# Weight ring freed of the output maps and the block matrix, weight casts begun beside the sums, kept weights stored over two tiles

### Which function is being tuned?

```python
def hybrid_layer(x, ...):
    h = rms_norm(x, norm1_g)
    proj = h @ w_in                      # 1024 -> 4608, split into u_a, v_a, x_b, g_a, g_b
    y_a = gmlp_mixer(u_a, v_a, ...)      # gelu(u) * (W_s layer_norm(gelu(v)) + b), blocks of 128
    y_b = s5_mixer(x_b, ...)             # 32 groups of 16 channels, 64 complex states each:
                                         # a scan over the whole sequence, + d * x, gelu, GLU
    merged = sigmoid(g_a) * (y_a @ w_branch_a) + sigmoid(g_b) * (y_b @ w_branch_b)
    x = x + merged @ w_out
    h2 = rms_norm(x, norm2_g)
    x = x + (silu(h2 @ w_ffn_gate) * (h2 @ w_ffn_up)) @ w_ffn_down
    return x
# then a final rms_norm over x
```

### What does the change do?

The ring no longer holds Om, its scratch and the stored block matrix: these go to the activation buffer, to hTb and to the space O_off, and a part of MR is computed by GpSimd (`far_steps`). The order of the ring's slots is set by `RING_ORDER`. GpSimd issues the casts of wB, v0 and v1 at steps 10 to 12; the output powers come behind the norms of tile 0, ahead of f0. A part of the `S`, `U`, all `xB` and all `KT` units move from `STEP` to `FIRST_ORDER`. `convert`, which wrote four down weights from w_f to w_d, is gone: each weight is cast in tile 0 (ten of them again in tile 1) and kept from the tile that `KEPT` names. The blocks of x_prev are staged in another order, with U_prev in two buffers. The rest of the diff does the same renumbering in the other engines' programs.

```diff
 
-LATE = tuple(("u", fc) for fc in range(6)) + (("mA", 1), ("wo", 1), ("d", 1, 1), ("d", 1, 2))
+KEPT = {("mA", 1): 1, ("wo", 1): 1, ("u", 0): 1, ("u", 1): 1, ("u", 2): 1, ("u", 3): 1, ("u", 4): 1, ("u", 5): 1, ("d", 1, 1): 1,
+        ("d", 1, 2): 1}
+RING_ORDER = (0, 3, 1, 2, 4)
 R_AFTER = (3, 7, 11, 15)
 Y_AFTER = (9, 13, 17, 21)
 
     5: (("U", 0), ("U", 1)),
     6: (("U", 2), ("U", 3)),
     8: (("MR", 0),),
-    9: (("MR", 1),),
-    10: (("bias", 0),),
-    12: (("S", 0), ("U", 4), ("S", 1), ("U", 5)),
-    13: (("S", 2), ("U", 6), ("S", 3), ("U", 7)),
-    14: (("S", 4), ("U", 8), ("S", 5), ("U", 9), ("KT", 0), ("KT", 1)),
-    15: (("S", 6), ("U", 10), ("S", 7), ("U", 11), ("KT", 2), ("KT", 3)),
-    16: (("S", 8), ("S", 9), ("KT", 4), ("KT", 5)),
-    17: (("S", 10), ("S", 11), ("KT", 6), ("KT", 7), ("U", 12), ("U", 13)),
-    18: (("S", 12), ("U", 14), ("S", 13), ("U", 15)),
-    19: (("xB", 0), ("S", 14), ("xB", 1), ("S", 15), ("xB", 2), ("xB", 3)),
+    10: (("MR", 1),),
+    11: (("U", 4), ("U", 5)),
+    12: (("U", 6), ("U", 7), ("bias", 0)),
+    14: (("S", 0), ("U", 8), ("S", 1), ("U", 9)),
+    15: (("S", 2), ("U", 10), ("S", 3), ("U", 11)),
+    16: (("S", 4), ("S", 5)),
 }
-FIRST_ORDER = (("v", 0), ("v", 1), ("sw", 0), ("v", 2), ("R", 0), ("f", 0), ("v", 3), ("R", 1), ("f", 1), ("R", 2), ("f", 2),
-               ("R", 3), ("f", 3), ("Y", 0), ("f", 4), ("Y", 1), ("sp", 0), ("f", 5), ("Y", 2), ("sp", 1), ("Y", 3),
+FIRST_ORDER = (("n", 0), ("n", 1), ("n", 2), ("n", 3), ("S", 6), ("S", 7),
+               ("U", 12), ("U", 13), ("U", 14), ("U", 15), ("xB", 0), ("xB", 1), ("xB", 2), ("xB", 3),
+               ("S", 8), ("S", 9), ("v", 0), ("S", 10), ("S", 11), ("v", 1), ("S", 12), ("S", 13), ("S", 14), ("S", 15),
+               ("sw", 0), ("KT", 0), ("KT", 1), ("KT", 2), ("KT", 3), ("f", 0), ("v", 2), ("R", 0),
+               ("KT", 4), ("KT", 5), ("KT", 6), ("KT", 7), ("v", 3), ("f", 1), ("R", 1), ("f", 2), ("R", 2),
+               ("f", 3), ("R", 3), ("Y", 0), ("f", 4), ("Y", 1), ("sp", 0), ("f", 5), ("Y", 2), ("sp", 1), ("Y", 3),
                ("sp", 2), ("sp", 3))
 OUT_FIRST = (("wo", 0), ("wo", 1), ("wo", 2), ("n", 0), ("wo", 3), ("n", 1), ("xB", 0), ("n", 2), ("n", 3))
 OUT_ORDER = (("xB", 0), ("wo", 0), ("wo", 1), ("wo", 2), ("n", 0), ("wo", 3), ("n", 1), ("v", 0), ("n", 2), ("v", 1),
...
 
     AL = Alloc(arena, ring_off)
     MR = [AL.get([32, 128], F32) for _ in range(2)]
-    tm4 = AL.get([32 * 4, 16], F32).rearrange("p (g s) h -> p g s h", s=4)
+    tm2 = AL.get([32 * 2, 16], F32).rearrange("p (g s) h -> p g s h", s=2)
+    Z1 = AL.get([32, 16], F32)
+    Z2 = AL.get([32, 16], F32)
     tm = Alloc(arena, ring_off + 32768).get([32, 16], F32)
-    Om = Alloc(arena, ring_off).get([32, 144], F32)
-    AL = Alloc(arena, ring_off + 18432)
-    tmo = AL.get([16, 64], F32)
-    a1, a2 = AL.get([32 * 8], F32), AL.get([32 * 8], F32)
-    kst = Alloc(arena, ring_off + 24576).get([32, 128], BF16)
+    tmp2 = Alloc(arena, scr_off).get([32 * 2, 16], F32).rearrange("p (g s) h -> p g s h", s=2)
+    Om = [Alloc(arena, act_off + 8192 * i).get([16, 128], F32) for i in range(2)]
+    kst = Alloc(arena, hTb_off).get([32, 128], BF16)
 
     AL = Alloc(arena, act_off + 16 * 1024)
     X1 = AL.get([32, 16], F32)
     X2 = AL.get([32, 16], F32)
...
 
-        return 1 if what in LATE else 0
+        return KEPT.get(what, 0)
 
     def converted(key):
 
-        what = what_of(key)
-        return key[1] == 0 and (what[0] != "d" or what in LATE) or key[1] == 1 and what in LATE
+        return key[1] <= kept_in(what_of(key))
 
     def kept_from(key):
 
-        return converted(key) and key[1] == kept_in(what_of(key))
+        return key[1] == kept_in(what_of(key))
+
+    def ring_slot(n):
+
+        return n if n < 3 else RING_ORDER[(n - 3) % NRING]
+
+    def occupant(n):
+
+        if n < 3 or n in (4, 7):
+            return None
+        return 0 if n == 3 else n - 4 if n < 7 else n - NRING
 
     def refill(engine, key):
 
-
-        n = load_no[key]
-        if n >= NRING:
-            s_free, v_free = used_by[n - NRING]
+        before = occupant(load_no[key])
+        if before is not None:
+            s_free, v_free = used_by[before]
             engine.wait_ge(s_free, v_free)
-            last = key_of[n - NRING]
+            last = key_of[before]
...
 
-            if n >= 8:
-                sync.wait_ge(A_psq, n - 7)
-                sync.wait_ge(E_T, n - 7)
+            sync.wait_ge(A_psq, n + 1)
+            sync.wait_ge(E_T, n + 1)
 
         def load_prev(n):
-            staged_free(n)
-            sync.dma_start(out=xb2[:, n // 4 % 2, n % 4, :],
-                           in_=x_prev[n * 128:(n + 1) * 128, :]).then_inc(L_x[n // 4 % 2][n % 4], 16)
+            if n >= 28:
+                staged_free(n - 4)
+            elif n >= 8:
+                staged_free(n - 8)
+            sync.dma_start(out=xb2[:, stage(n), n % 4, :],
+                           in_=x_prev[n * 128:(n + 1) * 128, :]).then_inc(L_x[stage(n)][n % 4], 16)
 
         def store(tt, b):
...
         sync.dma_start(out=g1b, in_=norm1_g.partition_broadcast(128)).then_inc(L_gb, 16)
+
         def chunks_in(i, U):
 
             sync.wait_ge(*copied(i))
             if i == 0:
-                sync.wait_ge(E_kt, 8)
+                sync.wait_ge(E_sw, 2)
+                sync.wait_ge(S_k, 16)
+                sync.wait_ge(P_mr, 1)
             sync.dma_start(out=U.rearrange("p g c -> p (g c)"),
                            in_=xt_d[i % 2].rearrange("s (h q) j c -> (s h) (q j c)", q=8)).then_inc(L_u[i % 2], 16)
 
...
+        def direct_zeros():
 
             sync.wait_ge(P_set, 6)
             sync.dma_start(out=k_dt[:, :, 0:128],
                            in_=zero_bf[0:16, :].unsqueeze(1).to_broadcast([16, 32, 128])).then_inc(S_k, 16)
+
+        def direct_out():
+
...
-        for n in range(8, NBLK):
+        for n in range(8, 28):
             load_prev(n)
         for b in range(4):
             load_x(0, b)
-        sync.wait_ge(P_om, 2)
-        sync.dma_start(out=g2b, in_=norm2_g.partition_broadcast(128)).then_inc(L_g2, 16)
         keep("wB")
-        direct_out()
-        chunks_in(0, U_own(0))
-        direct_in()
+        direct_zeros()
+        for n in range(28, NBLK):
+            load_prev(n)
         keep("v", 0)
         keep("v", 1)
         for b in range(4):
             load_x(1, b)
+        chunks_in(0, U_own(0))
         sync.wait_ge(V_s, s_prev(NUNIT, 0))
         sync.dma_start(out=gfb, in_=norm_f_g.partition_broadcast(128)).then_inc(L_gb2, 16)
-        for h in range(6):
+        keep("f", 0)
+        keep("f", 1)
+        direct_out()
+        direct_in()
+        sync.dma_start(out=g2b, in_=norm2_g.partition_broadcast(128)).then_inc(L_g2, 16)
+        for h in range(2, 6):
             keep("f", h)
         rows_to_columns(1)
         for h in range(2):
             load(1, "v", h)
         keep("glu")
+        to_keep = []
+
+        def take(tt, *what):
+
+            before = list(to_keep)
+            del to_keep[:]
+            if tt > kept_in(what):
+                load(tt, *what)
+            elif tt == kept_in(what):
+                to_keep.append(what)
+            for w in before:
+                keep(*w)
+
         for tt in range(NTILES):
             if tt:
                 for h in range(6):
-                    load(tt, "f", h)
+                    take(tt, "f", h)
...
-            def take(tt, *what):
-                if tt > 1 or tt == 1 and what not in LATE:
-                    load(tt, *what)
-                elif tt == kept_in(what) and what[0] != "u":
-                    keep(*what)
-
...
 
-        def convert(*keys):
-            for key in keys:
-                s = SLOT_NO[key]
-                size = SLOTS[s][1]
-                g.dma_start(out=w_d[s, :, 0:size], in_=w_f[s, :, 0:size]).then_inc(C[s], 16)
-
...
+        def far_steps(pair, last):
+
+            m = MR[1][:, :, 64 + 32 * pair:96 + 32 * pair].rearrange("p g (s h) -> p g s h", h=16)
+            r = 4 + 2 * pair
+            x1, x2 = (x.unsqueeze(2).to_broadcast([128, 32, 2, 16]) for x in (X1, X2))
+            ar, ai = (p[:, r:r + 2, :].rearrange("p s g -> p g s").unsqueeze(3).to_broadcast([128, 32, 2, 16])
+                      for p in (Pr, Pi_))
+            if not last:
+                count(g.tensor_tensor(out=tmp2, in0=x1, in1=ar, op=ALU.mult))
+                count(g.tensor_tensor(out=m, in0=x2, in1=ai, op=ALU.mult))
                 g.wait_ge(P_gen, n_gen)
-                count(g.tensor_tensor(out=Pc[:, :, k + 1:k + 1 + w], in0=m1, in1=m2, op=ALU.subtract))
+            else:
+                count(g.tensor_tensor(out=m, in0=m, in1=tmp2, op=ALU.add))
                 g.wait_ge(P_gen, n_gen)
-                count(g.tensor_tensor(out=m1, in0=xr, in1=yi, op=ALU.mult))
-                count(g.tensor_tensor(out=m2, in0=xi, in1=yr, op=ALU.mult))
-                g.wait_ge(P_gen, n_gen)
```

(215 more changed lines are left out.)

106 lines of the change are left out of this document (53 added, 53 removed).

### Where does the old version spend its time?

One profiled execution on the slowest core, in us unless ns is written; L12 is line 12 of the kernel. 1 busy time (PEld: TensorE's weight loads), 2 busy tenths in 40 slices (PEclk: granted clock), 3 DMA queues, 4 the chain that ended last, 5 costly groups with the idle time before them and its releaser, 6 DMA issues.

```text
span 2106.3 us, 33146 instructions; the slowest of 8 cores (2087.5 to 2106.3 us)
## 1 busy us (share of the span) xinstructions
PE 1944.7 (92%) x10694; PEld 941.7 (45%) x10694; DVE 1066.1 (51%) x1939; ACT 653.8 (31%) x1122; POOL 221.2 (11%) x415
## 2 busy tenths in 40 slices
PE   6796564879999999999999999999999999999998
PEld 4563231334444444444444444444444444444443
DVE  6844481436263825473556536562647174725412
ACT  6774322111324214321433232413241234213211
POOL 3363101100011001000110001000010011000000
PEclk9898886989999999999999999999999999999999
DMA  9853984698688686535664465545744564454333
GB/s 271 170 143 61 210 213 82 157 199 204 207 224 223 194 242 209 203 121 180 220 200 150 154 222 174 180 147 184 237 154 136 190 235 163 138 181 179 134 127 129
DMA packets 113750, 376.54 MB, mean 179 GB/s; under 512 B 42416, under 2 KB 59184, under 8 KB 82224
## 3 DMA queue, kind: packets, MB, share of 16 engines
q1 hardware_dynamic: 104880, 328.53, 46.6%
q0 software_dynamic: 6336, 42.21, 12.9%
q10 hardware_dynamic: 2368, 3.67, 0.6%
HBM read 355.24 MB, written 57.93 MB: 196 GB/s over the span
## 4 chain that ended last, share of the span: by engine, by line
PE 79%; DMA 11%; ACT 3%; issue 3%; DVE 1%; POOL 1%; SPq 1%; ACTq 0%; DVEq 0%; POOLq 0%
PE ps L1111 26%; PE ps L1098 15%; PE ps L1335 14%; PE ps L1295 5%; PE ps L1269 5%; DMA arena<-w_f 4%; DMA arena<-x_prev 3%; DMA xt_d<-arena 3%; PE ps L1040 3%; PE ps L1032 2%; PE ps L1276 2%; ACT arena L1355 1%; PE ps L1088 1%; PE ps L1146 1%; PE ps L1323 1%
## 5 line engine op out<-in xcount | busy, mean ns | idle before, releaser
L1111 PE MATMUL ps<-arena 128*128 128x512 bf16 (+2 forms) x2848 | 627.7, 381 | 15.0 <-DMA arena<-w_f 12.0
L1111 PEld LDWEIGHTS ps<-arena 128*128 128x128 bf16 x2848 | 276.1, 99 | 341.8 <-issue 28.9
L1098 PE MATMUL ps<-arena 128*128 128x512 bf16 x1536 | 344.4, 383 | 15.7 <-DVE arena L1867 12.2
L1335 PE MATMUL ps<-arena 128*128 128x512 bf16 x1320 | 286.2, 379 | 0.0
L1098 PEld LDWEIGHTS ps<-arena 128*128 128x128 bf16 x1536 | 149.4, 99 | 194.8 <-issue 26.1
L1594 ACT ACTIVATE arena<-ps 128x512 f32<-128x512 f32 x176 | 104.4, 597 | 417.3 <-PE ps L1111 397.1
L1355 ACT ACTIVATE arena<-arena 128x1024 bf16<-128x1024 f32 (+1 forms) x164 | 169.7, 1035 | 192.4 <-DVE arena L1998 137.3
L2068 DVE TENSOR_TENSOR arena<-arena,ps 128x512 bf16<-128x512 f32 x176 | 119.6, 685 | 195.1 <-PE ps L1111 182.2
L1335 PEld LDWEIGHTS ps<-arena 128*128 128x128 bf16 x1320 | 128.7, 98 | 154.1
L822 POOL TENSOR_TENSOR arena<-arena 128x1 f32<-128x1 f32 x128 | 45.2, 353 | 1428.0 <-ACT arena L1355 1168.3
L2077 DVE TENSOR_TENSOR arena<-arena,ps 128x512 f32<-128x512 f32 x64 | 39.9, 682 | 264.4 <-PE ps L1335 260.1
(11 more groups left out here) (169 smaller groups left out, 1979.0 us busy)
## 6 DMA issues: line engine op xcount, KB each, us to landing
arena<-w_d SPq DMA_DIRECT2D x184, 1024.0 KB, 6.4
arena<-w_f POOLq DMA_DIRECT2D x32, 1024.0 KB, 16.3
w_d<-arena SPq DMA_DIRECT2D x24, 1024.0 KB, 10.5
arena<-w_d SPq DMA_DIRECT2D x34, 512.0 KB, 5.2
arena<-x_prev SPq DMA_DIRECT2D x32, 512.0 KB, 15.2
arena<-x_own SPq DMA_DIRECT2D x32, 512.0 KB, 6.2
out<-arena SPq DMA_DIRECT2D x32, 512.0 KB, 3.0
arena<-w_d SPq DMA_DIRECT2D x14, 768.0 KB, 6.1
```

The source lines that it names most:

```text
L1098: t = pe.matmul(bank(key), w[:, k, i * 128:(i + 1) * 128], hTa[:, k, :], start=(k == 0), stop=(k == 7))
L1111: t = pe.matmul(bank(key)[:, t0:t1], w[:, k, ff * 128:(ff + 1) * 128], hTb[:, k, t0:t1], start=(k == 0), stop=(k == 7))
L1335: t = pe.matmul(bank(("d", tt, h, b)), act[:, f, b * 128:(b + 1) * 128], w[:, fi, :], start=(f == 0), stop=(f == NF - 1))
```

### How long did it take before?

| what | value |
|---|---|
| median time of 3 runs | 2104.95 us (2100.34 to 2106.38) |
| profiled execution, its own time | 2107.91 us |
| its span, slowest core (core 0) | 2106.3 us |
| spans of the eight cores | 2087.5 to 2106.3 us |
| TensorE busy (PE) | 1944.7 us, 92% |
| VectorE busy (DVE) | 1066.1 us, 51% |
| ScalarE busy (ACT) | 653.8 us, 31% |
| GpSimd busy (POOL) | 221.2 us, 11% |
| bytes moved by DMA | 376.54 MB, mean 179 GB/s |

### What happened to the run time?

The edit cost 0.75% of the run time.

The changed kernel took 2117.73 us (median of 5 runs, 2115.89 to 2125.14) against 2103.6 us (5 runs, 2100.34 to 2106.38): ratio 1.0075, 95% interval 1.0052 to 1.0098. It is slower by about 16 us, where 42 us less were forecast. All ratios here are of undisturbed runs alone, so they need not equal the quotient of two medians. Its profiled execution took 2117.73 us, with a span of 2116.1 us on core 0. TensorE's busy time is the same (1944.3 us against 1944.7 us), so what changed is where it waits, and early on its clock.

The account below looks back on a forecast made before the run. Up to about 450 us transfers hold TensorE back; behind that it is nearly always busy. Terms 15 + 35 - 8 = 42 us off 2105 gave 2063 us, range 2035 to 2088.

Parts of the forecast that it names:

- 35 of 55.9 us: Store of rows to xt_d (27.51 us) and weight cast (28.35 us) in the chain of waits: 35 us taken as removed.
- half of the summing matmuls: Half of the summing matmuls move behind the preliminary pass, covering the norm, the store of the rows and its return.
- 15 of the 32.4 us back: TensorE's preliminary-pass wait for x_prev blocks: 15 of 32.4 us won by dropping four down-weight conversions inside DRAM.
- The idle DMA stretch: DMA engines only 0.20 busy from 150 to 200 us; v casts start inside this stretch instead of behind it.
- About 8 us against: Cost of GpSimd's output powers before f casts, and four down weights cast and stored in tile 0: about 8 us.
- The way to a slower kernel that the forecast named: Late f casts and block matrix, plus tile 0 down casts, lose 55 us against 50 gained: 2110 us; slower: chance 0.05.

### Why was the prediction wrong?

The forecast was 42 us less than 2105 us; the change cost about 16 us (ratio 1.0075, and 1.0067 when it was measured again). Some words first: the sums and the swaps are the matmuls that make the state at the start of a core's own rows, the KT matmuls build the block matrix, and the f, v, glu, gate and down matmuls are those of the layer's weights. Times of a first or last matmul are medians of the eight cores.

**Main cause of the slowdown.** On VectorE the change also swaps two calls at the end of the sums: `start_state()` now stands before `v_norm(0, 0)`. The start of the state has to wait until TensorE has done the swaps, from 191 to 195 us, and then takes 10 us; only then does the norm free the buffer of the gelu, and only the gelu frees the PSUM bank that the KT matmuls need. TensorE waits there 12.5 to 12.9 us on every core. With those two lines put back and everything else of the change kept, the kernel stood at 0.9965 of the kernel before (0.9936 to 0.9995), against 1.0067 (1.005 to 1.0084) with them swapped: the edit is worth 1 - 0.9965 / 1.0067 = 1.0%, about 21 us (the two intervals leave 0.5 to 1.5%), more than the whole loss. The prediction never spoke of these lines. They look like a detail of order on an engine that is half idle. But they explain the sign, and not the size: without them the change gives about 7 us, and 35 of the 42 us stay missing.

**The store and the cast: "35 of 55.9 us" taken as removed.** This is the step that failed most. The forecast took 35 us of two transfers in the chain of waits as gone, the store of the rows to xt_d (27.51 us) and a weight cast (28.35 us). Both left the chain or shrank there (28.35 to 11.61 us). But the swaps, 21.1 us earlier, stand ahead of work that stood ahead of them before: the eight groups of KT matmuls, 11.4 and 7.7 us four at a time. At the last f matmul of tile 0, where both kernels have done the same work, the change was 1.8 us behind; with the two VectorE lines put back it was 14.5 us ahead, with what the conversions gave in it. In that trace 0.2 us of this was left at the first v matmul of tile 1 and 5.8 us at the first down matmul. So in place of 35 us, and 15 for the conversions, this trace shows 14.5 us for both, and not for long. The forecast also counted half of the summing matmuls as moved behind the pass; eight of the sixteen sums stood there before, and ten do now. What moved is xB, to a place ahead of eight of them.

A transfer that leaves a chain brings the next link to light. Here that was VectorE's sums, which now end the wait for the swaps (12.0 us, with the two lines put back as well; the kernel before did not wait there), and behind them the norm, the gelu and the bank. What stalls there also lowers the clock: 0.58 from 190 to 225 us against 0.92 without the second stall, and the first f matmuls took 8.56 us for a half against 6.85 us. The Trainium skill, TensorE: Matmul & The Clock Gate, Part 1, has two states, 1.2 and 2.4 GHz, and activity lifts the engine to the higher one; the two windows agree.

**The conversions: "15 of the 32.4 us back".** The forecast took 15 us of TensorE's wait for blocks of x_prev as won by dropping four conversions inside DRAM. The wait fell by 7.3 us on core 0 (8.6 us between the medians of the cores), and the pass ended 10.4 us earlier. The mechanism was right, the size was about half of the forecast, and it shortened the pass only with the new order: with the conversions put back into the changed kernel the pass ended 18.2 us later; taken out of the old kernel they took 15.6 us off the wait and 0.6 us off the pass, because TensorE then waited 9.2 us for VectorE's table of biases. With the conversions in flight the x_prev wait was 47.8 us, without them 22.2 us on the same core. The Trainium skill, DMA: Bandwidth & Descriptors, section "Queues, rings and completion order", says that a DMA engine takes turns between the queues that have work, packet by packet; the trace fits it, as 25.6 us of the wait came with another queue's transfers, though no row shows the turns themselves.

**The idle DMA stretch.** The v casts do start in it, as forecast. But casts of f2 and later ones need slots that the v blocks hold and stand in GpSimd's program behind the v blocks' rsqrt, so they went out at 248.6 us against 255.1 us before (core 0). The DMA engines then idled at 0.22 from 200 to 250 us in place of 0.20 from 150 to 200 us: beginning the first casts earlier moved the hole. The order on VectorE made it deep: with the two lines put back the cast of f2 went out at 231.1 us and the engines were 0.63 busy there.

**"About 8 us against".** This was the price of GpSimd's output powers ahead of the f casts and of four down weights cast and stored in tile 0. The down weights alone came to the whole of that term, so it was sized well: 50.4 us in place of 41.4 us from the first down matmul of tile 0 to the first f of tile 1, and 49.2 us when the down part alone was put into the old kernel. In that trace it went to the end (+8.9 us at tile 7), with a ratio of 1.002 (0.9999 to 1.0041). GpSimd's powers ahead of the f casts were no wait of their own that the trace shows: they ended at 210 us, and the f matmuls waited 9.2 us for a cast against 7.1 us before (medians of the cores). The way to a slower kernel that the forecast named ran through these two; only the down casts came true.

**A term not seen.** The casts of glu, mA0 and mB0 now run beside the transposes of tile 1's rows: 19.07 us for their issue against 7.16 us before, and the v blocks of tile 1 start 28.3 us behind the last f in place of 14.6 us. With these casts late the v blocks were on time, the glu waited 16.5 us again, and the gate matmuls started at 414.4 us as before that edit. This delay is paid for by the wait that it removes.

What stays open: how the missing 35 us divide among the waits behind the first f matmul. A kernel with both the VectorE order and the down part put back was not tried. With the two VectorE lines put back the trace shows 6.8 us less at the start of the last down stage, the ratios 21 us. Part of that gap is the one execution that was profiled: the mean span of its cores was 2095.9 us, that of all nine runs behind the ratio 2090.0 us, against 2105.2 us for the changed kernel. Another part is the kernel before, whose mean span stood 3.7 us higher beside the one than beside the other.

### What carries over to other kernels?

Before adding up the waits that a change removes, list every call whose order it alters, on the engines that look idle too, and ask of each which buffer or bank its neighbour frees; two swapped lines here (21 us) outweighed all that the transfers gave (about 7 us net). A wait taken off the chain is worth only the distance to the next link, so walk the chain on: sums, norm, gelu, bank, matmul. Compare two kernels where they have done the same work: a stage that starts earlier because work was put behind it is no lead. A load moved from a slack stage into a dense one is paid in full there: about 9 us, in the changed kernel and in the old one.

### What did the runs show of the hardware?

- A stall cost more than its length: a wait of 12.5 us taken away brought the next stage forward by 16.2 us. The granted clock of the 35 us around it rose from 0.58 to 0.92 (core 0), and the matmuls between the stall and that stage took 7.8 us in place of 11.3 us (medians of the cores).
- The issue of four DMA transposes took 13.2 to 25.5 us on the SyncE queue with casts in flight, over the eight cores, and 5.4 to 6.6 us with the casts held back.
- With four DRAM-to-DRAM conversions on GpSimd's queue the wait for loads on another queue was 45.3 us, and 23.2 us without them (medians of the cores).
